# Two Fourier feature tables built from split operands, and the constants' transfer cut in parts

## The diff under test

The constants come in three transfers instead of one, the identity ahead of weight tile 3 and the others behind tile 5. The tables move from tiles 14 and 18 to 16 and 20 and are made of three products of rounded parts each; ScalarE and VectorE make these parts at tiles 12 and 13, in storage of `mn`. The tables are copied out behind tiles 17 and 20 (15 and 18 before). The sums and the spreading of a norm's factor move by one row block of their tile.

```diff
-TABLES_AT, TABLES_OUT = (14, 18), (15, 18)
+TABLES_AT, TABLES_OUT = (16, 20), (17, 20)
...
+        feature_parts = mn[:, 2, :, :]
+        weight_parts = [mn[:, i, :, :].rearrange("p a s -> p (a s)") for i in range(2)]
...
-        CONST_DMAS = 2 * 16
+        CONST_DMAS = 3 * 16
...
-            sp.dma_start(con[:], consts).then_inc(const_landed, 16)
-            sp.dma_start(pos, positions).then_inc(const_landed, 16)
+            sp.dma_start(c("ident"), consts[:, CCOL["ident"][0]:CCOL["ident"][1]]).then_inc(ident_landed, 16)
...
             tiles(RING, 2 * RING)
+            rest_of = CCOL["axial_cos"][0]
+            sp.dma_start(con[:, rest_of:NC], consts[:, rest_of:NC]).then_inc(const_landed, 16)
+            sp.dma_start(c("head_ones"), consts[:, 0:CCOL["head_ones"][1]]).then_inc(const_landed, 16)
+            sp.dma_start(pos, positions).then_inc(const_landed, 16)
             sp.dma_start(mem, mem_t).then_inc(mem_landed, 16)
...
             def spread_column(col, count, half, at=stat):
+                pe.wait_ge(ident_landed, 16)
...
-                return {1: {1: lambda: sums(name)}, 2: {3: lambda: spread_factor(name)}}
+                return {1: {2: lambda: sums(name)}, 2: {4: lambda: spread_factor(name)}}
...
             def feature_table(i):
-                pe.wait_ge(fourier_landed, FOURIER_DMAS)
+                pe.wait_ge(feature_split, 2)
                 if i:
                     pe.wait_ge(table_copied, i)
-                pe.matmul(bank[:, 6, :], dft_feature[:, i * P:(i + 1) * P], f_w.rearrange("p g d -> p (g d)"), start=True,
-                          stop=True).then_inc(table_made, 1)
+                for at, (a, b) in enumerate(((0, 0), (0, 1), (1, 0))):
+                    mm = pe.matmul(bank[:, 6, :], feature_parts[:, a, i * P:(i + 1) * P], weight_parts[b], start=at == 0, stop=at == 2)
+                mm.then_inc(table_made, 1)
...
                     act.activation(h[:, j, 0, :], gate, ACT.Copy).then_inc(h_rounded, 1)
+                    if n == 0 and j == TABLES_AT[0] - 4:
+                        act.wait_ge(fourier_landed, FOURIER_DMAS)
+                        act.activation(feature_parts[:, 0, :], dft_feature, ACT.Copy).then_inc(feature_rounded, 1)
+                        act.activation(weight_parts[0], f_w.rearrange("p g d -> p (g d)"), ACT.Copy).then_inc(feature_rounded, 1)
                     if n == 0 and j in TABLES_OUT:
                         table_out(TABLES_OUT.index(j))
...
+                    if n == 0 and j == TABLES_AT[0] - 3:
+                        dve.wait_ge(feature_rounded, 2)
+                        dve.tensor_tensor(feature_parts[:, 1, :], dft_feature, feature_parts[:, 0, :].bitcast(F32),
+                                          ALU.subtract).then_inc(feature_split, 1)
+                        dve.tensor_tensor(weight_parts[1], f_w.rearrange("p g d -> p (g d)"), weight_parts[0].bitcast(F32),
+                                          ALU.subtract).then_inc(feature_split, 1)
...
             start(2, 0, KB // 2, start_hi, 2 * KP - 2, start_lo)
-            dve.wait_ge(const_landed, CONST_DMAS)
             factors("x0", col_x)
...
+            dve.wait_ge(const_landed, CONST_DMAS)
             down(0, "mix_norm", "mix", 0.5, {1: memory_factors, 3: memory_spread})
```

More of the change, by code:

```diff
@@ L276, in program @@
         vec_landed, mem_landed, const_landed = sem("vec_landed"), sem("mem_landed"), sem("const_landed")
+        ident_landed = sem("ident_landed")
         fourier_landed = sem("fourier_landed")
@@ L297, in program @@
         table_made, table_copied = sem("table_made"), sem("table_copied")
+        feature_rounded, feature_split = sem("feature_rounded"), sem("feature_split")
         v_rounded, v_split, a_turned_split = sem("v_rounded"), sem("v_split"), sem("a_turned_split")
```

## What the kernel has to compute

```python
x = x + 0.5 * swiglu(rms_norm(x, ffn1_norm), ffn1_w_gate, ffn1_w_up, ffn1_w_down)   # 1024 -> 2752 -> 1024
h = rms_norm(x, mix_norm)
u = h @ w_in
f_out = fourier_mixer(u[..., :512], fnet_w, fnet_b)      # 4 groups of 128 features
a_out = gqa_attention(...)
x = x + concatenate([f_out, a_out]) @ w_out
x = x + 0.5 * swiglu(rms_norm(x, ffn2_norm), ...)

def fourier_mixer(hf, fnet_w, fnet_b):
    g = hf.reshape(b, s, 4, 128)
    mixed = real(fft2(g, axes=(seq, feature), norm="ortho"))
    return einsum('bsgc,gcd->bsgd', mixed, fnet_w) + fnet_b
```

## The kernel as it stood

| what | value |
|---|---|
| median of three runs | 1233.29 us |
| the profiled execution: its time, and its span | 1232.41 us, 1230.6 us |
| granted TensorE clock, mean | 0.999 |
| TensorE (PE) busy | 1223.9 us, 99% |
| VectorE (DVE) busy | 937.8 us, 76% |
| ScalarE (ACT) busy | 663.9 us, 54% |
| share of the chain of waits | PE 93%, DVE 4%, issue 1%, ACT 1% |
| a plain gate-up tile, start to start (74.38 to 79.94 us) | 5.57 us |
| of it, sixteen products of 512 columns in the chain of waits | 3.65 us |

### Its profile

How to read it: one execution, slowest core, us unless ns; L and a number is a source line. 1 busy time by engine, 2 the same in 40 slices (tenths; PEclk the granted TensorE clock), 3 DMA queues, 4 the chain that set the end, 5 groups by cost and what they waited for, 6 DMA issues and landing times.

```text
span 1230.6 us, 18136 instructions
## 1 busy us (share of the span) xinstructions
PE 1223.9 (99%) x7434; PEld 1093.0 (89%) x7434; DVE 937.8 (76%) x1310; ACT 663.9 (54%) x883; POOL 32.9 (3%) x23
## 2 busy tenths in 40 slices
PE   9999999999999999999999999999999999999998
PEld 8888889978888888888898888889998898888887
DVE  7887766869777858988778777669968667877744
ACT  6666544556655544446556555454655555555532
POOL 0000000000000000540000000000000000000000
PEclk9999999999999999999999999999999999999999
DMA  8565665235455673556346555644445534555560
GB/s 319 200 216 180 226 206 171 72 136 199 177 184 192 209 229 111 194 186 220 123 161 215 202 177 195 215 168 162 148 145 184 185 137 145 200 202 177 199 208 35
DMA packets 52114, 221.74 MB, mean 180 GB/s; under 512 B 4640, under 2 KB 6976, under 8 KB 31552
## 3 DMA queue, kind: packets, MB, share of 16 engines
q1 hardware_dynamic: 51744, 220.32, 51.8%
q10 hardware_dynamic: 288, 0.27, 0.1%
HBM read 219.52 MB, written 1.05 MB: 179 GB/s over the span
## 4 chain that ended last, share of the span: by engine, by line
PE 93%; DVE 4%; issue 1%; ACT 1%; DMA 0%; SPq 0%; DVEq 0%; ACTq 0%
PE bank L428 40%; PE bank L486 17%; PE bank L448 8%; PE bank L432 7%; PE bank L473 5%; PE bank L442 4%; PE bank L531 2%; PE bank L823 2%; DVE wt L1365 1%; PE bank L508 1%; PE bank L534 1%; PE bank L858 1%; PE bank L513 1%; PE bank L841 0%; DMA raw<-weights 0%
## 5 line engine op out<-in xcount | busy, mean ns | idle before, releaser
L1365 DVE TENSOR_TENSOR wt<-raw,wt 128x2048 fp32r<-128x2048 f32 x202 | 464.2, 2300 | 68.0 <-ACT wt L988 67.6
L988 ACT ACTIVATE wt<-raw 128x2048 fp32r<-128x2048 f32 x202 | 385.8, 1910 | 114.7 <-PE bank L432 62.4
L428 PE MATMUL bank<-xn,wt 128*128 128x512 f32 x1280 | 311.7, 393 | 0.0
L428 PEld LDWEIGHTS bank<-xn,wt 128*128 128x128 f32 x1280 | 235.3, 188 | 47.1 <-issue 1.1
L428 PE MATMUL bank<-h,wt 128*128 128x512 f32 x1004 | 244.3, 392 | 0.0
L428 PEld LDWEIGHTS bank<-h,wt 128*128 128x128 f32 x1004 | 183.0, 188 | 34.6 <-issue 0.4
L486 PEld LDWEIGHTS bank<-xn,wt 128*128 128x128 f32 x1360 | 174.0, 191 | 7.6 <-DVE wt L1365 1.6
L486 PE MATMUL bank<-xn,wt 128*128 128x256 f32 x1360 | 177.4, 283 | 0.3 <-DVE wt L1365 0.2
L1485 DVE TENSOR_TENSOR scratch<-bank,rest 128x512 f32<-128x512 f32 x98 | 67.7, 691 | 86.2 <-ACT rest L1000 86.1
L1075 ACT ACTIVATE h<-scratch 128x256 fp32r<-128x256 f32 x88 | 36.8, 418 | 156.9 <-DVE scratch L1525 156.9
L448 PE MATMUL bank<-xn,wt 128*128 128x512 f32 x432 | 103.2, 391 | 0.0
(11 more groups left out here) (237 smaller groups left out, 1142.1 us busy)
## 6 DMA issues: line engine op xcount, KB each, us to landing
raw<-weights SPq DMA_DIRECT2D x158, 1024.0 KB, 4.9
raw<-weights SPq DMA_DIRECT2D x86, 512.0 KB, 4.9
raw<-weights SPq DMA_DIRECT2D x12, 256.0 KB, 4.7
k_t<-mem_t SPq DMA_DIRECT2D x2, 1024.0 KB, 7.0
raw<-weights SPq DMA_DIRECT2D x8, 128.0 KB, 4.1
out_t<-work SPq DMA_DIRECT2D x4, 256.0 KB, 2.3
x<-x_t SPq DMA_DIRECT2D x3, 256.0 KB, 5.2
v_s<-fourier SPq DMA_DIRECT2D x2, 256.0 KB, 5.4
```

Of the source, the lines that this page charges most:

```text
L428: return pe.matmul(out, hi, a.rearrange("p a s -> p (a s)"), start=first, stop=False, skip_group_check=True)
L988: act.activation(wt[t % RING][:, 0], raw[t % RING][:], ACT.Copy).then_inc(weight_hi, 1)
L1365: dve.tensor_tensor(wt[t % RING][:, 1], raw[t % RING][:], wt[t % RING][:, 0].bitcast(F32), ALU.subtract).then_inc(weight_lo, 1)
```

## A guess before measuring

TensorE, busy 99% of the span, was taken to set the end. The sum 1233.3 + 3.0 + 0.5 - 0.36 - 0.29 gave about 1236.1 us; the forecast was 1236.0 us, between 1234.5 and 1237.6.

## On the chip

Change in run time: +0.34%.

| | before | after |
|---|---|---|
| median of six runs | 1232.49 us (1232.45 to 1233.83) | 1237.15 us (1236.89 to 1237.50) |
| ratio after to before, 95% interval | | 1.0034 (1.0024 to 1.0044) |
| the profiled execution: span | 1230.6 us | 1235.1 us |
| granted TensorE clock, mean | 0.999 | 0.998 |

The kernel became slower by 4.66 us.

What follows compares the result with a forecast made beforehand.

Steps and rivals of the forecast that it cites:

- A new wait of 3.0 us on the copy: Ahead of the first down projection: TensorE waits for the second table's copy, now behind tile 20, ending near 131.92; adds 3.0 us.
- Nothing else behind that wait: Down projection behind the new wait: the forecast's sum lists no further cost there beyond the 3.0 us.
- 0.5 us on tile 15, as the splitting delays its low part: First gate-up stage: two ScalarE copies (some 0.8 us) make weight tile 15's low part late, at 91.5; adds 0.5 us.
- 0.36 us back from the two tables: First gate-up stage: three rounded products (0.69 us) replace a full-precision table (0.87 us); two tables save 0.36 us.
- 0.29 us back from the later sums: Second feed-forward stage: sums started 1.66 us after six products needing 1.37 us; a row block later saves 0.29 us.
- Nothing from the later constants: Later constants free the DMA queue, but nothing on TensorE waited for them; saves nothing.
- The way out that was named: Not slower if TensorE's later waits made good the copy's wait: only savings stay, 1232.7 us; chance of within 0.2%: 0.31.

## Afterwards

### Why the prediction was right, and what it missed

The forecast was slower, 1236.0 us (1234.5 to 1237.6); measured were 1237.15 us, against 1232.49 before. The direction and the wait were foreseen, but not the whole size: the forecast's sum adds 2.85 us to the time before, and 4.66 were measured. That the time still came within 1.2 us of the forecast is in part luck, as the sum started from 1233.3 us, the median of three executions, and six gave 1232.49. The main cause: the copy of the second table out of PSUM was put behind tile 20, while TensorE's wait for that copy stayed ahead of the whole down projection. That made TensorE stand for 2.81 us, so that the down projection began 3.00 us later, and its clock fell to half behind it, which cost 1.71 us more. That the wait is the cause is shown from both sides: the kernel before with that copy alone moved took 1237.17 us (ratio 1.0038, 1.0024 to 1.0051), and the changed kernel with the wait put where the bank is first needed took 1232.48 us against 1232.60 for the kernel before (0.9997, 0.9988 to 1.0006).

- *A new wait of 3.0 us on the copy.* Right. It was read from the order of ScalarE's program: rounding of tile 20 from 131.02 us, the copy right behind, 0.58 us long, while TensorE was done with the stage at 129 (these rows give 2.92 us, which was put at 3.0). The rounding came at 131.05, the copy ended at 131.95, and the down projection began 3.00 us later than before.
- *Nothing else behind that wait.* This was assumed without a word, by taking the products behind the wait at their usual length, and it is the step that failed. The granted clock was 0.50 from 132 to 135 us, and the first sixteen products took 5.34 us where 3.63 were usual: 1.71 us, nearly all of the 1.8 us by which the loss of 4.66 us exceeds the forecast's sum of 2.85. With twelve products of ones put into the idle stretch, the clock stayed at 1.00, the sixteen took 3.76 us and the kernel 1235.63 us. The page "TensorE: Matmul & The Clock Gate" of the Trainium skill, section "Part 1: The HAM clock gate", says that TensorE runs at 1.2 of its 2.4 GHz after it was idle, until activity releases it. The trace agrees in kind: 0.50 right behind the 2.81 us, and 1.00 again while the products ran.
- *0.5 us on tile 15, as the splitting delays its low part.* Right: 0.61 us. The two ScalarE copies at tile 12 push the chain of rest, scaling and low part behind them: the low part of weight tile 15 began at 89.04 us and not at 88.43. Tile 15, the first that takes its low part first, is the only one that TensorE had to wait for (0.45 us).
- *0.36 us back from the two tables.* Right in kind: 0.45 us, as three rounded products cost 0.65 us and not 0.69, against 0.87 us for one in full precision. The page "FP8 and Floating Point Precision" of the Trainium skill, section "TensorE Precision Notes", says that a true FP32 product takes four passes through the array. Four products of 0.23 us would take 0.92 us, by an estimate, and the 0.87 measured lie near it.
- *0.29 us back from the later sums.* Right: 0.30 us in the second gate-up stage, from its first product to its tile 3.
- *Nothing from the later constants.* Right as far as the traces show: ScalarE's rounding of weight tile 3 began at 19.31 us and not at 20.62, as the data came earlier, but TensorE began that tile at 23.81 us, 23.75 before. The later constants were not run alone.

So the savings (0.45 + 0.30) and the wait on tile 15 (0.61) nearly cancel, which is why the kernel with the wait moved later stands level with the one before. The way out that was named, waits later in the kernel that make good for the new one, did not come: in before TensorE's only waits were 1.0 us at the start and 0.2 us in the first stage. Its price, 1232.7 us, also left out the wait on tile 15.

### What to carry to other kernels

When work moves to a later place in one engine's program, look up every wait on it that did not move: here one number in a table put a copy behind the last full tile, and a wait that had cost nothing while the copy stood behind tile 18 cost 4.7 us. A wait should stand where the thing is first needed, here the second half of the down projection, where the same late copy cost nothing. And an idle stretch of TensorE is to be priced with what can follow it: here 3.00 us for the later start, and 1.71 us for products behind it at half clock.

### What was not expected of the hardware

In the changed kernel the granted clock fell to 0.50 behind an idle stretch of 2.81 us, and its mean was 0.997 or 0.998 in all six executions, against 0.999 or 1.000 in 19 of the kernel before. The loss behind such a stretch differed: 1.71 us in the profiled execution of the changed kernel, 2.92 us in that of the kernel with the copy alone moved. There the clock fell earlier, before the first product (0.93 from 129 to 132 us), and came back later, near 138.4 and not 135.4 us. In two other executions of that kernel no fall of this size is on record (mean 1.000). Twelve products of ones (2.84 us) that filled the stretch kept the clock at 1.00.
